# A decoder layer on eight cores: another order of the lists of ScalarE and VectorE at three places

## The diff under test

Three pieces of the lists of ScalarE and VectorE are put in another order. No operation is added or left out, and the list of TensorE and that of GpSimd stay. In the first group ScalarE takes the high part of query 1 ahead of the split of query weight 3, the split of query weight 4 and the copy of v go further back, and VectorE adds query 1's bias ahead of the first logits. At the attention's end low and high parts of the outputs change places with copies of the turned probabilities. Around the third x1 tile ScalarE normalises the last block one tile later.

```diff
--- before.py
+++ after.py
@@ -787,19 +787,19 @@
             high("q", 2)
             sc.wait_ge(*used("e", KT // 2 - 1))
             sc.activation(v_tmp[:, :], bank[B_V][:, 0:NK], ACT.Identity, bias=cols[:, C_BV:C_BV + 1]).then_inc(v_sum, 1)
+            q_high(1)
             high("q", 3)
             exps(0)
-            q_high(1)
             exp_sink(0)
-            high("q", 4)
             q_high(2)
             exps(1)
+            exp_sink(1)
+            high("q", 4)
+            prob_out(0)
+            q_high(3)
+            prob_out(1)
+            high("q", 5)
             v_out()
-            exp_sink(1)
-            q_high(3)
-            for j in range(2):
-                prob_out(j)
-            high("q", 5)
             for g in range(1, DUETS - 1):
                 first, second = 2 * g, 2 * g + 1
                 exps(first)
@@ -833,8 +833,8 @@
             rden_out(PAIRS - 3)
             prob_out(PAIRS - 2)
             halo_exps()
+            prob_out(PAIRS - 1)
             o_high(PAIRS - 3)
-            prob_out(PAIRS - 1)
             exp_sink(PAIRS - 1)
             rden_out(PAIRS - 2)
             ple_out(0, 1)
@@ -868,8 +868,9 @@
                     normalise_z(1)
                     normalise_z(2)
                 if k == 1:
+                    ple_out(1, 1)
+                if k == 2:
                     normalise_z(3)
-                    ple_out(1, 1)
                 if k >= 1 and k + 2 < KT:
                     high("g", k + 2)
                 if k == KT - 2:
@@ -1007,15 +1008,15 @@
             ve.tensor_tensor(hsink[0:HR, :], hal[0:HR, H_SINK:H_SINK + KV], hal[0:HR, H_INV:H_INV + KV], ALU.mult)
             own()
             ve.wait_ge(table_in, 16)
+            add_q(1)
             logits(0)
-            add_q(1)
             low_q(1)
             add_q(2)
             logits(1)
             low_q(2)
             inverse(0)
+            inverse(1)
             add_q(3)
-            inverse(1)
             prob_out(0)
             low_q(3)
             prob_out(1)
@@ -1062,15 +1063,15 @@
             inverse(PAIRS - 2)
             ve.wait_ge(ple_ps, 1)
             ve.tensor_copy(ple[:, 0, 0:HALF], bank[B_PLE[0][0]][:, :]).then_inc(ple_first_ok, 1)
-            divide_o(PAIRS - 3)
             low_o(PAIRS - 4)
             prob_out(PAIRS - 2)
-            low_o(PAIRS - 3)
+            divide_o(PAIRS - 3)
             prob_out(PAIRS - 1)
             ve.wait_ge(h_turned, 1)
             ve.tensor_copy(hprobT[:, :, :].rearrange("p h r -> p (h r)"), bank[B_H][:, 0:KV * HR])
             ve.tensor_copy(hprobT_first[0:HALO, :, :].rearrange("p h r -> p (h r)"),
                            bank[B_H][0:HALO, KV * HR:2 * KV * HR]).then_inc(h_probT, 1)
+            low_o(PAIRS - 3)
             ve.wait_ge(h_exp, 1)
             ve.tensor_tensor(hden[0:HR, :], hden[0:HR, :], hesink[0:HR, :], ALU.add)
             own()
```

## The computation

```python
def sliding_window_attention(x, w_qkv, b_qkv, sinks, w_o):
    ...
    logits = scores - slopes * dist.astype(jnp.float32)
    logits = jnp.where(valid, logits, -jnp.inf)
    ...
    m = jnp.maximum(jnp.max(logits, axis=-1, keepdims=True), sink)
    pexp = jnp.exp(logits - m)
    denom = jnp.sum(pexp, axis=-1, keepdims=True) + jnp.exp(sink - m)
    probs = (pexp / denom).astype(vb.dtype)
    out = jnp.einsum('bkgnqs,bnskd->bnqkgd', probs, vb).reshape(B, S, H * HD)
    return out @ w_o

def reference(x, p, ...):
    for i in range(DEPTH):
        mix = sliding_window_attention(x, ...)
        x = layer_norm(ALPHA * x + mix, ln1_g[i], ln1_b[i])
        ple = (p[i] @ ple_w[i]) * jax.nn.sigmoid(x @ ple_gate_w[i] + ple_gate_b[i])
        ffn = conv_ffn(x, ffn_w_up[i], ffn_conv_w[i], ffn_conv_b[i], ffn_w_down[i])
        x = layer_norm(ALPHA * x + ffn + ple, ln2_g[i], ln2_b[i])
    return x
```

## Where the time went without the edit

| what | value |
|---|---|
| time, median of 3 | 321.67 us |
| the profiled execution's own time | 322.24 us |
| span of the profiled execution, slowest core | 320.5 us (cores 319.4 to 320.5) |
| PE busy | 308.6 us (96%) |
| DVE (VectorE) busy | 214.4 us (67%) |
| ACT (ScalarE) busy | 182.8 us (57%) |
| POOL (GpSimd) busy | 193.4 us (60%) |
| PE's share of the chain that ended last | 86% |

### Its profile

The page is one execution under the profiler, slowest core; times in us unless marked ns, Lnnn a source line. Parts: engine busy times, 40 slices in busy tenths (PEclk is TensorE's granted clock), DMA queues, the critical chain, the costliest instruction groups (busy, mean ns, idle before and its releaser), DMA issues.

```text
span 320.5 us, 5907 instructions; the slowest of 8 cores (319.4 to 320.5 us)
## 1 busy us (share of the span) xinstructions
PE 308.6 (96%) x2229; PEld 284.6 (89%) x2229; DVE 214.4 (67%) x399; ACT 182.8 (57%) x343; POOL 193.4 (60%) x100
## 2 busy tenths in 40 slices
PE   7998999999999999999999999999999999999991
PEld 7998889879997788999999999999999999999980
DVE  2685767967966466376655596796697778634465
ACT  4658878877314639765555555555555555557400
POOL 1006383608920465999996666667777766698700
PEclk9999999999999999999999999999999999999997
DMA  7999712513494196666666665565555565682003
GB/s 185 313 311 309 286 65 67 157 42 109 104 295 151 44 273 218 190 195 193 194 195 211 185 184 185 172 193 162 175 180 175 181 187 198 196 263 66 0 2 131
DMA packets 16764, 55.63 MB, mean 174 GB/s; under 512 B 2256, under 2 KB 2656, under 8 KB 16736
## 3 DMA queue, kind: packets, MB, share of 16 engines
q1 hardware_dynamic: 16736, 55.25, 55.4%
HBM read 54.19 MB, written 1.05 MB: 172 GB/s over the span
## 4 chain that ended last, share of the span: by engine, by line
PE 86%; DMA 4%; ACT 3%; SPq 3%; DVE 2%; issue 1%; DVEq 0%; ACTq 0%
PE bank L329 26%; PE bank L331 25%; PE bank L330 25%; DMA raw<-w_q 4%; PE bank L403 2%; PE bank L438 2%; PE bank L496 2%; SPq L295 1%; PE bank L424 1%; ACT w0h L703 1%; ACT prob L724 1%; PE bank L524 1%; PE bank L446 1%; ACT x1h L865 1%; PE bank L541 0%
## 5 line engine op out<-in xcount | busy, mean ns | idle before, releaser
L896 ACT ACTIVATE tap<-bank,cols 128x256 f32<-128x256 f32 x44 | 24.9, 566 | 68.2 <-PE bank L331 68.2
L1272 POOL TENSOR_TENSOR w1l<-raw,w1h 128x1024 fp32r<-128x1024 f32 x14 | 36.7, 2622 | 30.4 <-ACT w1h L703 30.4
L1207 DVE SCALAR_TENSOR_TENSOR tap<-bank,cols,tap 128x256 f32<-128x256 f32 x44 | 21.2, 482 | 44.4 <-ACT tap L896 43.9
L1272 POOL TENSOR_TENSOR w4l<-raw,w4h 128x1024 fp32r<-128x1024 f32 x13 | 33.2, 2557 | 17.5 <-ACT w4h L703 17.5
L1272 POOL TENSOR_TENSOR w2l<-raw,w2h 128x1024 fp32r<-128x1024 f32 x14 | 41.1, 2934 | 4.5 <-ACT w2h L703 4.5
L1272 POOL TENSOR_TENSOR w5l<-raw,w5h 128x1024 fp32r<-128x1024 f32 x12 | 35.7, 2977 | 9.6 <-ACT w5h L703 9.6
L1272 POOL TENSOR_TENSOR w0l<-raw,w0h 128x1024 fp32r<-128x1024 f32 x5 | 12.4, 2484 | 27.5 <-ACT w0h L703 27.5
L331 PE MATMUL bank<-x1h,w5l 128*128 128x258 f32 x88 | 25.0, 284 | 0.0
L329 PE MATMUL bank<-x1h,w5h 128*128 128x258 f32 x88 | 24.9, 282 | 0.0
L330 PE MATMUL bank<-x1l,w5h 128*128 128x258 f32 x88 | 24.8, 282 | 0.0
L930 DVE TENSOR_TENSOR w0l<-raw,w0h 128x1024 fp32r<-128x1024 f32 x10 | 24.0, 2400 | 0.0
(11 more groups left out here) (375 smaller groups left out, 1084.1 us busy)
## 6 DMA issues: line engine op xcount, KB each, us to landing
raw<-w_up SPq DMA_DIRECT2D x44, 512.0 KB, 5.6
raw<-w_down SPq DMA_DIRECT2D x22, 512.0 KB, 4.6
raw<-w_o SPq DMA_DIRECT2D x8, 512.0 KB, 5.0
raw<-w_gate SPq DMA_DIRECT2D x8, 512.0 KB, 5.9
pre<-first_in SPq DMA_DIRECT2D x8, 392.0 KB, 8.4
raw<-w_q SPq DMA_DIRECT2D x6, 512.0 KB, 12.9
raw<-w_ple SPq DMA_DIRECT2D x2, 512.0 KB, 6.9
g_b<-ln_g SPq DMA_DIRECT2D x2, 512.0 KB, 8.9
```

Source lines behind the costliest of these rows:

```text
L896: sc.activation(tap[a][:, :], up_bank(kind, f)[:, HALO:NQ], ACT.Identity, scale=cols[:, c + 2:c + 3], bias=cols[:, c + 3:c + 4]).then_inc( ...
L1207: ve.scalar_tensor_tensor(tap[a][:, :], src[:, 1:1 + TOK], cols[:, c + 1:c + 2], tap[a][:, :], ALU.mult, ALU.add)
L1272: gp.tensor_tensor(w[1][:, :], raw[u % RAW][:, :], f32(w[0][:, :]), ALU.subtract).then_inc(w_lo_gp, 1)
```

## Forecast, written ahead of the run

TensorE was taken to bound the kernel, waiting at three places for ScalarE and VectorE; 1.0 - 0.15 + 0.41 = 1.26 us less gave 320.4 us, with a range of 319.9 to 321.2 us.

## Measured

Run time stayed within half a per cent, down by 0.18%.

The ratio of the time after to the time before is 0.9982, with a 95% interval of 0.9974 to 0.9991: faster by 0.3 to 0.8 us. The time after, 321.26 us, is the median of 11 executions, and the time before, in the same comparison, 321.94 us, the median of 15; the others (337 us and more) had a slowed die and are left out of both. The ratio is not the quotient of the two medians, which is 0.9979. The forecast was 1.26 us less.

What follows compares the result with a forecast made beforehand.

Steps and rivals of the forecast that it cites:

- the x1 tile: Third x1 tile: without ScalarE's 1.44 us idling its high part comes about 1.5 us sooner; TensorE's 0.41 us wait goes.
- TensorE sets the pace behind it: Behind the three changed places TensorE sets the pace, so the shift gained there stays.
- 1.0 us from the first group of pairs: First group: third query product starts 0.75 us earlier, copies of turned probabilities give about 0.25 us more, 1.0 us in all.
- earlier copies of the turned probabilities: First group: copies come ahead of the last query's low part, giving about 0.25 us more before the next group.
- The attention's end: End of the attention: copies gain perhaps 0.2 us, the moved subtraction costs 0.35 us, a loss of 0.15 us.
- The gain of 0.2 us from earlier copies: End of the attention: probability copies come sooner and gain perhaps 0.2 us.
- The loss behind the halo's division: End of the attention: a low part ahead of the halo's division, which releases the output projection, costs 0.35 us.

Runs made afterwards that it cites:

- second half of the piece alone: Kernel before with only probability copies ahead of the last query's low part and pair 1's inverse ahead of query 3's bias; ratio 0.9991 (0.9976 to 1.0007).

## Looking back

### Why the prediction was partly wrong

**The outcome and its main cause.** The change makes the kernel 0.68 us faster (321.94 to 321.26 us, medians; ratio 0.9982, 0.9974 to 0.9991). The main cause is the piece around the third x1 tile: with this piece alone the kernel took 321.29 us where the kernel before took 321.89 us, ratio 0.9974 (0.9961 to 0.9988), and in the traces it brings the third gate tile 0.57 to 0.59 us nearer to the output projection on a usual core. The direction was right and the size was not: 1.26 us less was forecast, to 320.4 us, and the time lies 0.06 us above the range given. By the ratio the change is 0.18%, inside the 0.2% to which the forecast gave a chance of 0.20 only. The forecast started from 321.67 us, a median of three; from the 321.94 us of the comparison its 1.26 us would lead to 320.7 us, still 0.6 us under the measured time.

**What was right.** At the x1 tile the forecast was that ScalarE's idle time for the last normalised block would go, that the third tile's high part would come about 1.5 us sooner, and that TensorE's wait would go. All of that is there: from the second tile's high part to the third's it is 2.08 us instead of 3.79 us, 1.7 us less. That TensorE sets the pace behind it held too: from the third gate tile to the last matmul it was 205.18 us before and 205.19 us after.

**The step that failed: 1.0 us from the first group of pairs.** The forecast was that the scores of pair 1 would stop waiting, so that the third query product starts 0.75 us earlier, and that earlier copies of the turned probabilities bring 0.25 us more. It took the wait of 1.13 us of those scores as one that stands in every execution and on every core. It was read from core 5, the slowest core of one execution, and there it had a cause of its own: the third query weight tile landed late, ScalarE began to split it at 22.97 us, and on the seven other cores at 21.33 to 21.70 us. On those seven the third query product started 6.9 to 7.1 us after the first scores; the new order starts it at 7.3 us, later, since the tile's split now waits for the query's high part. The scores of pair 2 wait for VectorE's copy of the turned probabilities, and this copy starts 11.3 us after the first scores in either order: in the old one behind the third query product, its bias and pair 1's inverse, in the new one behind that product and the turning by TensorE that follows it, with bias and inverse already done. The product came 0.37 us later and the stretch behind it became 0.37 us shorter (5.23 to 4.86 us), so a usual core gained 0.02 us (12.15 to 12.13 us). The forecast's 0.25 us for that stretch had a wrong reason too: it named copies coming ahead of the last query's low part, but on VectorE pair 0's copy stood ahead of that low part before the change already; what moved out from before it was pair 1's inverse. With this second half of the piece alone the scores of pair 2 came only 0.04 us earlier, since there the inverse waits for pair 1's exponentials and the exponential of its sink. With the whole piece in the first group alone the kernel took 321.81 us, ratio 0.9990 (0.9978 to 1.0003). Core 5 itself did gain the forecast amount, 1.04 us (13.17 to 12.13 us; 0.67 us at the third query product and 0.37 us behind it), but one core that is late in one execution isn't the median.

**What that piece does instead.** It takes the landing of the tile out of the chain. With the load of that tile put behind 344 KB of other loads, the old order took 324.39 us (ratio 1.0068) and the new order 321.53 us (0.9989): 2.9 us between them. Without such a delay the spread of the cores' arrival at pair 2's scores fell from 1.1 to 0.04 us; what that is worth in the time lies within the interval of that piece alone (0.9978 to 1.0003).

The Trainium skill, page "PSUM — Partial Sum Buffer", section "Engine vs sequencer instructions", says that the queues of ScalarE, VectorE and GpSimd are strictly first in, first out. The trace agrees: with the late load and the old order ScalarE stood on one core 3.34 us before the split of a tile that had not landed, though the exponentials behind it in its list had all their logits by 23.5 us and the split began at 24.07 us.

**The x1 piece was mis-sized: 0.41 us forecast, 0.57 us measured.** The 0.41 us was the idle time that the profile shows before the gate tile, and it counts from the modelled end of the small halo product before it. By the starts, which are measured, the distance from the turning of the fourth tile to the gate tile went from 0.92 us to 0.36 us: the matmuls overlap by 0.14 us where nothing holds the next one.

The Trainium skill, page "Perfetto Trace Analysis", section "Tensor Engine Instruction (MATMUL, LD_WEIGHTS)", says that a matmul's end is estimated from its size and not observed. The trace agrees: after the change the gate tile starts at 106.82 us, while the row before it, which starts at 106.67 us and takes 0.29 us, would end at 106.96 us.

**The attention's end: a loss of 0.15 us forecast, 0.02 us measured with this piece alone and 0.03 us in the full change.** The gain of 0.2 us from earlier copies was right. The loss behind the halo's division was put at 0.35 us and is 0.2 us: with this piece alone the last product with v starts 0.2 us earlier, the halo's division gives that back, and the time does not move (ratio 0.9995, 0.9979 to 1.0010).

**The sum, corrected.** Mean of the 8 cores of the two profiled executions: 0.10 us earlier at the first scores, which nothing in the change explains; 0.69 us less from there to the last matmul: 0.56 us less at the x1 piece, 0.16 us less in the first group of pairs (0.13 us of it the eighth part of core 5's 1.04 us) and 0.03 us more at the attention's end; 0.10 us more behind the start of the last matmul (7.08 to 7.19 us). Together the spans are 0.68 us shorter (319.76 to 319.08 us), as the times say. Not settled is how often the tile lands late on the core that ends last: in the profiled execution of the x1 piece alone three cores were late by 0.2 to 0.35 us at the third query product, and that kernel was as fast as the full change within the intervals.

### What to carry to other kernels

Before a wait on the slowest core is put into a sum, look at the same instruction on the other cores: if it ends in a transfer that landed late there alone, the sum holds for that core and execution and not for the median. Take gains on TensorE from start to start of its matmuls, not from the idle time shown. Where one wait is removed, follow the other chains to the next meeting point; here three different chains (bias and inverse behind the product, pair 1's exponentials, the turning behind a later product) each let the same copy start 11.3 us after the first scores.

### What the runs showed of the hardware

TensorE's granted clock fell in the first group on one core whose wait had grown. With the tile loaded late and the old order, core 3 waited 2.30 us before the scores of pair 1 (at 27.88 us), and from 29.4 to 31.5 us the clock stood at 0.50, which is 1.2 GHz. Views of stretches of core 3 (columns: us, busy time and instructions of each engine, granted clock, DMA share, GB/s):

```profile
24.00:27.80 3.80, 1.58 (x14) 1.37 (x12) 0.42 (x3) 3.73 (x13) 2.35 (x1) 1.00 1.01 333
27.80:29.40 1.60, 1.52 (x15) 1.39 (x16) 0.97 (x5) 1.16 (x2) 0.64 (x1) 0.82 0.90 269
29.40:31.50 2.10, 2.10 (x12) 2.01 (x11) 1.93 (x10) 1.66 (x7) 1.76 (x2) 0.50 1.03 341
31.50:33.00 1.50, 1.50 (x12) 1.50 (x12) 0.00 (x0) 1.32 (x6) 0.36 (x1) 0.76 1.14 366
```

The third query product took 4.1 us on that core (29.57 to 33.71 us) instead of 2.9 to 3.0 us. With the wait of 1.13 us of core 5 before the change the clock stayed at 1.00 in these stretches, and so it did with the late tile on core 7, which waited 2.0 us. So core 3 paid twice: the third query product started 2.6 us later than usual, and from there to the scores of pair 2 it took 6.06 us instead of 5.25 us. In three of the four timed executions of this kernel the longest core had a mean clock of 0.989 or 0.990, and the time was 324.3 to 324.5 us; in the fourth no core was below 0.993, and it was 323.8 us.

On core 3 VectorE stood 0.44 to 0.48 us before the same reciprocal of pair 1's inverse, before the change, after it and with the second half of the first group's piece alone, with nothing that the profile names as its releaser; the reciprocal of pair 0 followed its addition within 0.1 us. The cause stayed open, and no run tried it.
